# Gated activations moved by DMA to a rounded tile and transposed from there, one chunk later in each pair

## The chip, the cores and the metric

The kernel runs on one core of a Trainium2 chip. The metric is the device time of one execution in microseconds, as the median of several runs. The core has TensorE (matmuls, into PSUM), VectorE (DVE in the profile), ScalarE (ACT), GpSimd (POOL) and SyncE (SP, which here only issues DMAs), and 16 DMA engines.

## What is computed

Two layers of a streaming encoder over 256 frames of width 2048, in float32. Each layer is a token mixer (layer 0: differential attention, layer 1: a spatial-gating MLP) beside a cross-attention into 256 memory tokens, an output projection, and a SwiGLU FFN with 5632 hidden channels:

```
def swiglu(h, w_gate, w_up, w_down):
    return (jax.nn.silu(h @ w_gate) * (h @ w_up)) @ w_down

for i in range(2):
    ...
    x = x + jnp.concatenate([tok, cross], axis=-1) @ w_out
    x = x + swiglu(rms_norm(x, norm_ffn_g[i]), ffn_w_gate[i], ffn_w_up[i], ffn_w_down[i])
```

## The kernel before, in words

**Products.** Every large product is done in float32 from two rounded parts: an operand is split into a high part of the kind float32r (rounded) and a low part, the rest, of the same kind, and high x high, high x low and low x high are added up in PSUM (L607 to L609, L736 to L738). A 512 KB load brings a chunk of weights (256 rows by 512 columns, two tiles) into a ring of four places, `raw`; ScalarE writes `w_hi` (L1036), VectorE `w_lo` (L1474), each three chunks ahead of TensorE (`AHEAD`). A chunk is 12 matmuls of 128x128 by 512 columns.

**FFN.** 11 pairs of blocks of 512 hidden channels (gate and up), 16 chunks each (`plan.seq`: gate, up, gate, up, ...), pairs 1 to 8 in a hardware loop of two pairs a turn, then two halves of the down projection. Three times in a pair (units 2, 4, 6, so chunks 4 and 5, 8 and 9, 12 and 13) two chunks are multiplied in seven products instead of eight (`seven_first`, `seven_second`). For that the weights are summed (VectorE, the pair's first sums GpSimd), the sums split by ScalarE (`high_sums`, L1042) and VectorE (`low_sums`, L1501), and the products are collected in four banks, `sums`. `seven_second` starts with three matmuls on a ready operand, waits for the split sums, and before the product that opens `sums[3]`, its tenth matmul, waits for T_free if it is the pair's first.

**The step around the change.** When a pair is done, VectorE adds its gate and up halves (L1742, L1745), ScalarE applies Silu into `y` (L1193), VectorE multiplies with up into `y` (L1731) and raises `y_ready`. `y` holds the 256 frames by 512 channels. At a hook in the following pair TensorE transposes its 8 tiles of 128x128 with the identity `ident` (`transpose4`, L663), in float32, into `sums[2]` and `sums[3]` of that pair; ScalarE writes the high part of the result (`high_part`, L1084), VectorE the low part (`low_part`, L1599), which raises T_free. The down projection reads both at its end. `GATE_HOOK = 3` is the chunk of the pair ahead of which that stands: TensorE runs it ahead of chunk 3's matmuls, ScalarE and VectorE ahead of the splits that they do at step 3, those of chunk 6 (`early`).

**Order.** Each engine has a hand-written program; what stands earlier in it is done first. At step c of a pair ScalarE and VectorE split chunk c + 3. ScalarE's order from step 0 of a pair: w_hi of chunk 3; Silu (the event of step 0); w_hi of chunk 4; w_hi of chunk 5 (half, one tile), high sums; the hidden tile's high part; w_hi of chunk 6. VectorE's: w_lo 3; additions and y; w_lo 4; w_lo 5 (half); low sums; the hidden tile's low part; w_lo 6; w_lo 7; the second sums. SyncE loads chunk n when chunk n - 4 is split. ScalarE also issues DMAs: in pair 0 it spills the stream x_res to DRAM in four transfers (L1410), in the first down half it fetches it back (L1417), at steps 1, 3, 5 and 7; at the end it stores the output (L1376, L1455).

Of the kernel before, what the change touches and what calls it, by code (L numbers as in the profile page):

```python
# [19 lines left out]
F32 = mybir.dt.float32  # L20
F32R = mybir.dt.float32r
ALU = mybir.AluOpType
ACT = mybir.ActivationFunctionType
AX = mybir.AxisListType

P = 128
D = 2048
SEQ = 256
TOK = SEQ // P
MEM = 256  # L30
BLOCK = 512
# [11 lines left out]
HPB = BLOCK // HD  # L43
# [78 lines left out]

MIX_PLACE = {2: 2, 4: 0, 6: 1}
MIX_SPLIT = (4, 6, 2)
GATE_HOOK = 3
PAIR_CHUNKS = 2 * IN_CHUNKS
TAIL_UNITS = 4
DOWN = (Plan(DOWN_CHUNKS, (4, 6, 9, 11, 14, 16, 19)), Plan(DOWN_CHUNKS, (5, 7, 10, 12, 15, 17), TAIL_UNITS))
# [101 lines left out]
def trunk(nc, x, mem, rel_bias, norm_mix_g, norm_mem_g, norm_ffn_g, mem_w_kv, mem_q_norm_g,  # L230
# [4 lines left out]
    with ctx:  # L235
        sem = lambda name: ctx.enter_context(nc.semaphore(name))
        sb = lambda name, shape, dt=F32: ctx.enter_context(nc.sbuf_tensor(name, shape, dt))


        guest = ExitStack()  # L240
# [25 lines left out]
        mix_lo2 = guest.enter_context(nc.sbuf_tensor("mix_lo2", [P, 4, P], F32R))  # L266
        guest.close()
        mem_kT = sb("mem_kT", [P, 2, MEM_HEADS, MEM])
        mem_v = sb("mem_v", [P, 2, TOK, BLOCK])
        y = sb("y", [P, TOK, BLOCK])  # L270
        ident = sb("ident", [P, P])
        cols = sb("cols", [P, ROWS])
        rstd = sb("rstd", [P, 6, TOK])
        ssq = sb("ssq", [P, TOK, QT])
# [155 lines left out]
        partial_made = sem("partial_made")  # L430
        gate_summed = sem("gate_summed")
        x_spilled = sem("x_spilled")
        x_fetched = sem("x_fetched")
        first_hi = sem("first_hi")

# [1 line left out]


        def per_turn(pairs):
            return dict(chunk=PAIR_CHUNKS * pairs, t=pairs, y=pairs, split_t=2 * pairs, evac=pairs, sq=0, sums=0, pow=0,  # L440
                        step=(2 * len(GATE_UP.sevens) + 1) * pairs, seven=len(GATE_UP.sevens) * pairs, partial=pairs,
                        gate=TOK * pairs, mix=0)
        assert PAIR_CHUNKS % RING == 0
# [9 lines left out]
        def wait(engine, sem, value):  # L453

            if not isinstance(value, int) or value > 0:
                engine.wait_ge(sem, value)

        def ktile(banks, a):

            return bank[banks + a // 2][:, (a % 2) * SEQ:(a % 2 + 1) * SEQ]  # L460
# [123 lines left out]
        def _(pe):  # L584
# [65 lines left out]
            def transpose4(tile, loaded=None):  # L650

                if loaded is not None:
                    pe.wait_ge(loaded, 16)
                else:
                    tally.add("y")
                    pe.wait_ge(y_ready, tally.at("y"))
                wait(pe, T_free, tally.at("t"))
                wait(pe, s_free, asked["diff_scores"])
                wait(pe, exp_done, asked["cross_scores"])
                wait(pe, at_copied, asked["transposed"])  # L660
                for a in range(HPB):
                    for t in range(TOK):
                        last = nc.tensor.transpose(ktile(t_banks[0], a)[:, t * P:(t + 1) * P], tile(t, a), ident[:, :])  # L663
                last.then_inc(transposed, 1)
                tally.add("t")

            def y_tile(t, a):
                return y[:, t, a * P:(a + 1) * P]

# [15 lines left out]
            def after(kind, j):  # L685

                if kind in ("mem_keys", "keys", "queries", "cross", "hidden", "outputs", "cross_out"):
                    transpose4(y_tile)
                elif kind == "stream":
                    transpose4(tile_of(x_res, j))  # L690
                elif kind == "final":
                    pe.wait_ge(x_final, j + 1)
                elif kind == "collected":
                    pe.wait_ge(y0_copied, tally.at("partial"))
                    pe.wait_ge(partial_made, tally.at("partial"))
                elif kind in ("mem_values", "values", "spatial"):
                    tally.add("evac")
                    pe.wait_ge(evacuated, tally.at("evac"))
                    if kind == "spatial" and j < 2:
                        spatial_weights(j)  # L700
# [263 lines left out]
            for layer, blocks in enumerate((A_BLOCKS, B_BLOCKS)):  # L964
                for b, (kind, j, _) in enumerate(blocks):
                    steps, hook = layer_steps(layer, b, lambda at: cross_step(layer, at), diff_step)
                    previous += outputs_due(layer, b)

                    run_block(previous, stream_T, IN_CHUNKS, ((0,) if layer == 0 else (6,)) if b == 0 else (), steps, hook)
                    previous = [(kind, j)]  # L970

                if layer == 0:

                    previous += [("outputs", QT - 2)]
                    bases = (2 * parity[0], 2 * (parity[0] ^ 1))
                    for i, (b, c) in enumerate(TAIL_CHUNKS):
                        diff_step(QT - 1, i, tail_steps)
                        if i == HOOK + 1:
                            for p in previous:
                                after(*p)  # L980
                        product(mixer_T, (bases[b], bases[b] + 1), c, OUT_ORDER, c == 0, False, (0, OUT_SPARE) if b == 0 else ())
                    diff_step(QT - 1, 2 * OUT_EARLY, tail_steps)


                    wait(pe, s_free, HEADS)
                    t_banks[0] = O_BANKS
                    bases += (T_BANKS,)
                    for i, (b, c) in enumerate(END_CHUNKS):
                        if i == END_TRANSPOSE:
                            after("outputs", QT - 1)  # L990
                        if i in END_SUM_T:
                            after("stream", END_SUM_T.index(i))
                        product(mixer_T, (bases[b], bases[b] + 1), c, OUT_ORDER, c == 0, c == OUT_CHUNKS - 1,
                                (OUT_EARLY,) if b == 0 else ())
                    t_banks[0] = T_BANKS
                    previous = [("stream", 2)]
                    first = 3
                else:
                    first = 0
                for j in range(first, QT):  # L1000
                    run_block(previous, mixer_T, OUT_CHUNKS, (0, OUT_EARLY) if j == 0 else (), order=OUT_ORDER)
                    previous = [("stream", j)]

                banks = (2 * parity[0], 2 * (parity[0] ^ 1))
                run_pair(0, plan_of(0), stream_T, buffers(0), banks, {HOOK: previous}, fresh=True)
                hidden = {GATE_HOOK: [("hidden", 0)]}
                with pe.Fori(0, (LATE - 2) // TURN_PAIRS) as turn:
                    tally.enter(turn)
                    for pair in (1, 2):
                        run_pair(pair, plan_of(pair), stream_T, buffers(pair), banks, hidden)  # L1010
                    tally.leave((LATE - 2) // TURN_PAIRS)
                for pair in range(LATE - 1, PAIRS):
                    run_pair(pair, plan_of(pair), stream_T, buffers(pair), banks, hidden)
                run_pair(PAIRS, DOWN[0], hidden_T, down_sums[0], banks, hidden, fresh=True)
                if layer == 0:
                    events = {HOOK: [("stream", 0)], DOWN_NEXT: [("stream", 1)],
                              DOWN_DONE_T: [("collected", 0), ("stream", 2)]}
                else:
                    events = {DOWN_NEXT: [("final", 1)]}
                run_pair(PAIRS + 1, DOWN[1], hidden_T, down_sums[1], banks, events, fresh=True, end=(layer == 1))  # L1020
                parity[0] ^= 1
                previous = [("stream", QT - 1)]
# [3 lines left out]
        def _(act):  # L1026
# [160 lines left out]
            def take_pair(layer):  # L1187

                scrap_free()
                for t in range(TOK):  # L1190
                    tally.add("gate")
                    act.wait_ge(gate_summed, tally.at("gate"))
                    last = nc.scalar.activation(y[:, t, :], partial[:, 2 * t, :], ACT.Silu, scale=factor(act, (N_FFN0, N_FFN1)[layer], t))  # L1193
                last.then_inc(evacuated, 1)
# [146 lines left out]

            act.wait_ge(consts, 1)
            nc.scalar.activation(lam[:, 5:6], halves[:, 0:1], ACT.Copy)
            act.wait_ge(cols_ready, 1)
            memory_piece(0)
            act.wait_ge(raw_loaded[0], 16)
# [31 lines left out]
            for layer, blocks in enumerate((A_BLOCKS, B_BLOCKS)):  # L1378
# [42 lines left out]
                    events.setdefault(c, []).append(lambda j=j: spill(j))  # L1421
                run_pair(0, plan_of(0), buffers(0), banks, events, GATE_UP_HIGH)

                def hidden_events(hidden):
                    return {0: [lambda: take_pair(layer)],
                            GATE_HOOK: [lambda: stage2("hidden", layer, hidden)]}

                with act.Fori(0, (LATE - 2) // TURN_PAIRS) as turn:
# [701 lines left out]
```

## Time and profile before

| | |
|---|---|
| median of 3 runs | 2350.67 us (2350.33 to 2351.11) |
| the profiled execution | 2351.09 us |
| its span, first to last instruction | 2349.2 us |
| granted TensorE clock, mean | 1.000 of full speed |
| TensorE busy | 2342.0 us |
| VectorE busy | 1782.8 us |
| ScalarE busy | 1254.4 us |
| GpSimd busy | 171.2 us |
| DMA | 449.54 MB, 191 GB/s |

The first four rows say how long one execution takes and that the clock was full throughout; the others how long each engine was at work within it. A timeline row shows the start and length of an instruction, or of a run of equal ones (x8), in us from the span's start. TensorE's matmuls overlap, so their cost is the distance from one start to the next, and not their length.

### The profile page before, as it was taken

How to read it: one execution, taken by the hardware profiler on the slowest of the kernel's cores; microseconds unless marked ns; L12 is line 12 of the kernel's file. 1: busy time of each engine (PE TensorE's matmuls, PEld its weight loads, DVE VectorE, ACT ScalarE, POOL GpSimd, SP SyncE). 2: the span in 40 equal slices, each digit the busy share in tenths (PEclk: the TensorE clock that was granted, in tenths of full speed). 3: DMA queues.
4: the chain of work that ended last, by engine and by line, in shares of the span. 5: the costliest groups of instructions: out<-in, count | busy, mean ns of one | idle time of the engine just before them, and what ended most of it. 6: DMA issues, size and time to landing. Idle time of an engine off the chain costs nothing.

```text
span 2349.2 us, 29254 instructions
## 1 busy us (share of the span) xinstructions
PE 2342.0 (100%) x10548; PEld 1897.8 (81%) x10548; DVE 1782.8 (76%) x2181; ACT 1254.4 (53%) x1558; POOL 171.2 (7%) x120
## 2 busy tenths in 40 slices
PE   9999999999999999999999999999999999999999
PEld 7888888888788888888888888888888888888887
DVE  6555666656988888889898546655988888889887
ACT  7645555545655555555555554444655555555453
POOL 1000110000011121000000000000111011100000
PEclk9999999999999999999999999999999999999999
DMA  8665555556666666667556755556666665666664
GB/s 265 209 185 152 161 162 162 161 165 203 206 193 188 200 188 195 196 196 225 191 193 194 237 157 169 176 175 200 204 202 185 198 192 187 198 197 227 199 205 157
DMA packets 235044, 449.54 MB, mean 191 GB/s; under 512 B 14893, under 2 KB 19122, under 8 KB 234674
## 3 DMA queue, kind: packets, MB, share of 16 engines
q1 hardware_dynamic: 224274, 430.01, 58.9%
q10 hardware_dynamic: 10656, 18.00, 2.2%
q8 instruction: 72, 1.18, 0.2%
q14 instruction: 42, 0.34, 0.1%
HBM read 441.64 MB, written 6.32 MB: 191 GB/s over the span
## 4 chain that ended last, share of the span: by engine, by line
PE 98%; ACT 1%; DVE 1%; issue 0%; DMA 0%; SPq 0%; POOL 0%; ACTq 0%; DVEq 0%
PE bank L609 25%; PE bank L607 25%; PE bank L608 25%; PE bank L736 6%; PE bank L738 6%; PE bank L737 6%; PE bank L663 2%; PE bank L858 1%; PE bank L883 0%; PE bank L628 0%; ACT w_hi L1036 0%; PE bank L712 0%; PE bank L832 0%; PE bank L807 0%; DMA raw<-in_mem_w_kv_dram 0%
## 5 line engine op out<-in xcount | busy, mean ns | idle before, releaser
L1474 DVE TENSOR_TENSOR w_lo<-raw,w_hi 128x1024 fp32r<-128x1024 f32 (+1 forms) x816 | 958.2, 1188 | 493.3 <-ACT w_hi L1036 492.0
L1036 ACT ACTIVATE w_hi<-raw 128x1024 fp32r<-128x1024 f32 (+1 forms) x815 | 815.7, 1010 | 776.9 <-PE bank L609 722.0
L607 PE MATMUL bank<-w_hi,hT_hi 128*128 128x512 f32 x1600 | 638.7, 399 | 0.0
L609 PE MATMUL bank<-w_hi,hT_lo 128*128 128x512 f32 x1600 | 635.3, 397 | 0.0
L608 PE MATMUL bank<-w_lo,hT_hi 128*128 128x512 f32 x1600 | 630.9, 394 | 0.0
L607 PE MATMUL bank<-w_hi,aT_hi 128*128 128x512 f32 x912 | 363.5, 399 | 0.0
L609 PE MATMUL bank<-w_hi,aT_lo 128*128 128x512 f32 x912 | 360.6, 395 | 0.0
L608 PE MATMUL bank<-w_lo,aT_hi 128*128 128x512 f32 x912 | 359.4, 394 | 0.0
L608 PEld LDWEIGHTS bank<-w_lo,hT_hi 128*128 128x128 f32 x1600 | 300.7, 188 | 71.7
L609 PEld LDWEIGHTS bank<-w_hi,hT_lo 128*128 128x128 f32 x1600 | 300.4, 188 | 71.3
L607 PEld LDWEIGHTS bank<-w_hi,hT_hi 128*128 128x128 f32 x1600 | 300.5, 188 | 69.7
L609 PEld LDWEIGHTS bank<-w_hi,aT_lo 128*128 128x128 f32 x912 | 171.2, 188 | 41.9
L608 PEld LDWEIGHTS bank<-w_lo,aT_hi 128*128 128x128 f32 x912 | 171.3, 188 | 40.5
L607 PEld LDWEIGHTS bank<-w_hi,aT_hi 128*128 128x128 f32 x912 | 171.3, 188 | 40.1
L1042 ACT ACTIVATE aT_hi<-sum_raw 128x2048 fp32r<-128x2048 f32 x52 | 99.5, 1914 | 75.6 <-DVE sum_raw L1494 75.6
L1501 DVE TENSOR_TENSOR aT_lo<-sum_raw,aT_hi 128x2048 fp32r<-128x2048 f32 x52 | 119.0, 2289 | 8.4 <-ACT aT_hi L1042 8.4
L2058 POOL TENSOR_TENSOR sum_raw<-raw 128x1024 f32<-128x1024 f32 x16 | 38.5, 2406 | 575.5 <-DMA raw<-in_ffn_w_up_dram 575.5
L2086 POOL TENSOR_TENSOR pow_out<-pow_in,halves 128x8 f32<-128x8 f32 (+1 forms) x16 | 40.8, 2552 | 396.6 <-DVE pow_in L1541 396.6
L736 PE MATMUL bank<-aT_hi,mix_hi 128*128 128x512 f32 x174 | 69.1, 397 | 0.0
L737 PE MATMUL bank<-aT_lo,mix_hi 128*128 128x512 f32 x174 | 68.8, 395 | 0.0
L738 PE MATMUL bank<-aT_hi,mix_lo 128*128 128x512 f32 x174 | 68.6, 394 | 0.0
L2086 POOL TENSOR_TENSOR rstd<-pow_in,halves 128x2 f32<-128x2 f32 x6 | 6.0, 1008 | 757.6 <-DVE pow_in L1541 757.6
(220 smaller groups left out, 2446.8 us busy)
## 6 DMA issues: line engine op xcount, KB each, us to landing
raw<-in_ffn_w_gate_dram SPq DMA_DIRECT2D x176, 512.0 KB, 3.8
raw<-in_ffn_w_up_dram SPq DMA_DIRECT2D x176, 512.0 KB, 4.5
raw<-in_ffn_w_down_dram SPq DMA_DIRECT2D x176, 512.0 KB, 4.5
raw<-in_a_w_in_dram SPq DMA_DIRECT2D x104, 512.0 KB, 3.8
raw<-in_b_w_in_dram SPq DMA_DIRECT2D x72, 512.0 KB, 3.8
raw<-in_a_w_out_dram SPq DMA_DIRECT2D x40, 512.0 KB, 3.7
raw<-in_b_w_out_dram SPq DMA_DIRECT2D x40, 512.0 KB, 3.8
raw<-in_mem_w_kv_dram SPq DMA_DIRECT2D x32, 512.0 KB, 4.7
```

Of the source, the lines that this page charges most:

```text
L607: nc.tensor.matmul(o, hi[:, k, rows], w_hi[:, slot, a, :], start=(first and a == 0), stop=False)
L608: nc.tensor.matmul(o, hi[:, k, rows], w_lo[:, slot, a, :], start=False, stop=False)
L609: last = nc.tensor.matmul(o, lo[:, k, rows], w_hi[:, slot, a, :], start=False, stop=(last_one and a == CHUNK_KT - 1))
L663: last = nc.tensor.transpose(ktile(t_banks[0], a)[:, t * P:(t + 1) * P], tile(t, a), ident[:, :])
L736: nc.tensor.matmul(o, hi, weight_hi, start=first, stop=False)
L737: nc.tensor.matmul(o, hi, weight_lo, start=False, stop=False)
L738: return nc.tensor.matmul(o, lo, weight_hi, start=False, stop=last_one)
L1036: nc.scalar.activation(w_hi[:, slot, 0:tiles], raw[:, slot, 0:tiles], ACT.Copy).then_inc(hi_ready, 1)
L1042: nc.scalar.activation(weights[0], weights[2][:, :, :], ACT.Copy).then_inc(sums_hi, 1)
L1474: nc.vector.tensor_tensor(w_lo[:, slot, 0:tiles], raw[:, slot, 0:tiles], w_hi[:, slot, 0:tiles].bitcast(F32), ALU.subtract).then_inc(chunk ...
L1501: nc.vector.tensor_tensor(lo, total[:, :, :], hi.bitcast(F32), ALU.subtract).then_inc(sums_split, 1)
L2086: nc.gpsimd.tensor_tensor(dest, pow_in[:, q % 2, 0:count], halves[:, 0:count], ALU.pow).then_inc(pow_given, 1)
```

## The change

The 8 transposes of each pair's gated activations take their data from `y_tiles`, a tile of the kind float32r, with an identity of that kind, `ident_r`, which ScalarE copies once at the start. ScalarE moves `y` into `y_tiles` with two DMAs, one for each 128 frames, in its event of step 1 (`MOVE_HOOK`), behind a wait for `y_ready`; the bits aren't changed. TensorE waits for the landing of both (`y_moved`). The hook moves from 3 to 4 on all three engines. This holds for the calls in pairs 1 to 10 and for the one in the first down half, in both layers: 22 calls. All other transposes stay as they are.

```diff
-GATE_HOOK = 3
+GATE_HOOK = 4
+MOVE_HOOK = 1
...
         mem_kT = sb("mem_kT", [P, 2, MEM_HEADS, MEM])
+        y_tiles = guest.enter_context(nc.sbuf_tensor("y_tiles", [P, TOK, BLOCK], F32R))
+        guest.close()
         mem_v = sb("mem_v", [P, 2, TOK, BLOCK])
...
+        ident_r = sb("ident_r", [P, P], F32R)
...
+            def transpose_moved():
+
+                tally.add("y")
+                tally.add("moved", TOK)
+                pe.wait_ge(y_moved, tally.at("moved") * 16)
+                wait(pe, T_free, tally.at("t"))
+                for a in range(HPB):
+                    for t in range(TOK):
+                        last = nc.tensor.transpose(ktile(t_banks[0], a)[:, t * P:(t + 1) * P].bitcast(F32R),
+                                                   y_tiles[:, t, a * P:(a + 1) * P], ident_r[:, :])
+                last.then_inc(transposed, 1)
+                tally.add("t")
...
-                hidden = {GATE_HOOK: [("hidden", 0)]}
+                pe.wait_ge(ident_rounded, 1)
+                hidden = {GATE_HOOK: [("moved", 0)]}
...
+            nc.scalar.activation(ident_r[:, :], ident[:, :], ACT.Copy).then_inc(ident_rounded, 1)
...
+                def move_y():
+
+                    act.wait_ge(y_ready, tally.at("y", 1))
+                    for t in range(TOK):
+                        act.dma_start(y_tiles[:, t, :].bitcast(F32), y[:, t, :]).then_inc(y_moved, 16)
+
                 def hidden_events(hidden):
-                    return {0: [lambda: take_pair(layer)],
+                    return {0: [lambda: take_pair(layer)], MOVE_HOOK: [move_y],
                             GATE_HOOK: [lambda: stage2("hidden", layer, hidden)]}
```

## Rows read from the trace of the kernel before

**Rows 1.** The page: busy time of TensorE; the chain that ended last, by engine

```profile
PE 2342.0 (100%) x10548; PEld 1897.8 (81%) x10548; DVE 1782.8 (76%) x2181; ACT 1254.4 (53%) x1558; POOL 171.2 (7%) x120
...
PE 98%; ACT 1%; DVE 1%; issue 0%; DMA 0%; SPq 0%; POOL 0%; ACTq 0%; DVEq 0%
```

**Rows 2.** Timeline of TensorE, pair 2: start, length, line, tiles

```profile
655.32 0.40 PE L607 MATMUL bank<-w_hi,hT_hi 128*128 128x512 f32 x1
...
663.72 1.04 PE L663 MATMUL bank<-ident,y 128*128 128x128 f32 x8
664.51 0.48 PE L607 MATMUL bank<-w_hi,hT_hi 128*128 128x512 f32 x1
664.83 0.40 PE L608 MATMUL bank<-w_lo,hT_hi 128*128 128x512 f32 x1
```

**Rows 3.** Timeline of TensorE, start of the kernel, 256-column matmuls

```profile
8.12 1.12 PE L628 MATMUL bank<-w_hi,aT_lo 128*128 128x256 f32 x8
9.08 1.12 PE L628 MATMUL bank<-w_lo,aT_hi 128*128 128x256 f32 x8
```

**Rows 4.** Weight loads of L663 and L607: ns min/median/max, first and last start

```profile
L663 PEld LDWEIGHTS bank<-ident,y x352: 138/140/144, 45.3 to 2116.6; 128*128 128x128 f32 x176
...
L607 PEld LDWEIGHTS bank<-w_hi,hT_hi x1600: 186/188/192, 106.5 to 2106.6; 128*128 128x128 f32 x178
```

**Rows 5.** Timeline of TensorE, pair 2, chunk 5's second part

```profile
668.80 0.40 PE L736 MATMUL bank<-w_hi,mix_hi 128*128 128x512 f32 x1
...
670.89 0.40 PE L736 MATMUL bank<-aT_hi,mix_hi 128*128 128x512 f32 x1
```

**Rows 6.** Timeline of VectorE and ScalarE, pair 2; in brackets idle time before

```profile
660.68 1.57 ACT L1036 ACTIVATE w_hi<-raw 128x1024 fp32r<-128x1024 f32 x2
661.38 1.41 DVE L1731 SCALAR_TENSOR_TENSOR y<-partial,rstd,y 128x512 f32<-128x512 f32 x2 [0.19 <-DVE partial L1745]
662.15 1.91 ACT L1042 ACTIVATE aT_hi<-sum_raw 128x2048 fp32r<-128x2048 f32 x1
...
664.45 2.28 DVE L1501 TENSOR_TENSOR aT_lo<-sum_raw,aT_hi 128x2048 fp32r<-128x2048 f32 x1
...
666.65 1.28 DVE L1599 TENSOR_TENSOR aT_lo<-bank,aT_hi 128x512 f32 x2
...
667.85 2.35 DVE L1474 TENSOR_TENSOR w_lo<-raw,w_hi 128x1024 fp32r<-128x1024 f32 x2
```

**Rows 7.** Timeline: pair start (PE) and y (DVE), first and last of 20 pairs

```profile
611.11 0.39 PE L607 MATMUL bank<-w_hi,hT_hi 128*128 128x512 f32 x1
618.42 1.41 DVE L1731 SCALAR_TENSOR_TENSOR y<-partial,rstd,y 128x512 f32<-128x512 f32 x2 [0.19 <-DVE partial L1745]
...
2064.03 0.40 PE L607 MATMUL bank<-w_hi,hT_hi 128*128 128x512 f32 x1
2069.59 1.42 DVE L1731 SCALAR_TENSOR_TENSOR y<-partial,rstd,y 128x512 f32<-128x512 f32 x2
```

**Rows 8.** DMAs of ScalarE: issue ns min/median/max, landing us; busy time and DMA share, windows

```profile
L1455 ACTq DMA_DIRECT2D out_dram<-x_res x2: 351/352/352, 2345.0 to 2346.4; - x2
DMA to landing us min/median/max: 2.3/2.4/2.4
...
L1410 ACTq DMA_DIRECT2D x_dram<-x_res x8: 520/581/611, 570.9 to 1648.6; - x8
DMA to landing us min/median/max: 3.7/5.1/6.4
...
662.30:665.00 2.70, 2.70 (x17) 2.31 (x16) 2.70 (x4) 1.86 (x2) 0.00 (x0) 1.00 0.00 0
```

**Rows 9.** Timeline of TensorE, pair 1: the transposes, idle time before them

```profile
620.18 1.06 PE L663 MATMUL bank<-ident,y 128*128 128x128 f32 x8 [0.50 <-DVE y L1731]
```

More of the change, by code:

```diff
@@ L432, in trunk @@
         x_spilled = sem("x_spilled")
+        ident_rounded = sem("ident_rounded")
+        y_moved = sem("y_moved")
         x_fetched = sem("x_fetched")
@@ L439, in per_turn @@
         def per_turn(pairs):
-            return dict(chunk=PAIR_CHUNKS * pairs, t=pairs, y=pairs, split_t=2 * pairs, evac=pairs, sq=0, sums=0, pow=0,
+            return dict(moved=TOK * pairs, chunk=PAIR_CHUNKS * pairs, t=pairs, y=pairs, split_t=2 * pairs, evac=pairs, sq=0, sums=0, pow=0,
                         step=(2 * len(GATE_UP.sevens) + 1) * pairs, seven=len(GATE_UP.sevens) * pairs, partial=pairs,
@@ L688, in after @@
                     transpose4(y_tile)
+                elif kind == "moved":
+                    transpose_moved()
                 elif kind == "stream":
```

## The prediction

> **What bounds the kernel now.** First the page's busy times and its chain: TensorE is busy for the whole span, and the chain of work that ended last runs over it for 98% [rows 1]. So what counts is TensorE's own time plus each wait that it would newly have. The other engines have slack, but in a fixed order: what they must deliver by a given chunk is a deadline, and the change moves deadlines.
>
> Second, TensorE's timeline around one call of the transposes (pair 2 of the first FFN) [rows 2]. The pair begins at 655.32; I call that T0 and count from there. Three chunks of 12 matmuls fill 8.40, so a 512-column matmul of the rounded kind takes 0.2333. Then 8 transposes come at 663.72, and the second matmul behind them starts at 664.83. Without the transposes it would have started at 663.72 + 0.23 = 663.95, so the 8 cost 0.88, or 0.110 each.
>
> Third, the deadlines behind that call. Chunk 5's second part starts at 668.80, and its tenth matmul, the first that goes into a bank in which the transposed tiles stood, at 670.89, which is T0 + 15.57 [rows 5]. It waits on T_free. Now T_free comes when VectorE has written the low part: 666.65 + 1.28 = 667.93, T0 + 12.61 [rows 6]. The slack is 3 us.
>
> **The change, part by part.** It touches 11 calls in each layer, 22 in all, 176 transposes.
>
> (a) Transposes of the rounded kind. No row shows a 128-column one. Nearest are the 256-column matmuls of that kind: 8 in 9.08 - 8.12 = 0.96, 0.120 each [rows 3]. With 0.2333 for 512 columns this makes a line of 0.443 ns per column and 7 ns more, at 128 columns 0.063. Bounds: 0.057 (that line without its offset) and, nothing gained, 0.110; a jump of the cost per column below 256 is rival 4. I take 0.063: both rows lie on a line with hardly an offset, and the weight load of today's transposes is the short one, 140 ns beside 188 for the matmuls [rows 4]. 8 then cost 0.50 in place of 0.88, 0.38 less in a call: 22 x 0.38 = 8.4 us if nothing else were late.
>
> Behind the rows, a rule: the Trainium skill, "TensorE: Matmul & The Clock Gate", section "LDWEIGHTS (loading the stationary operand)", gives a weight load as columns / 1.2 in ns, so 107 ns for 128. If loads follow each other at that pace, no transpose comes more often and (a) brings nothing. Today's 0.110 agrees with that as well as with two passes over the data; no row separates them. The same result stands among the rivals (2).
>
> (b) The move. In its event of chunk 1 ScalarE now waits for y_ready and issues two transfers of 256 KB, SBUF to SBUF. Today it doesn't wait there: it goes from w_hi of chunks 4 and 5 straight into the high part of the weight sums, at 662.15 [rows 6]. y ends at 661.38 + 1.41 = 662.79, T0 + 7.47 [rows 6]. Over the 20 pairs that have this chain (pairs 1 to 10 of both layers) this end, Y, is 7.52 on the mean; the first is 618.42 + 1.41 - 611.11 = 8.72, the last 6.98 [rows 7].
> Issue: 0.35 for 256 KB to DRAM, 0.52 to 0.61 for 512 KB in the FFN [rows 8]. I take 0.35 each, by size; above, 0.6; nothing below, since each transfer has to be issued.
> Landing: 2.3 to 2.4 from the issue for 256 KB, 3.7 the least and 5.1 the median for 512 KB beside weight loads [rows 8]. The DMA engines are empty from 662.3 to 665.0, where most of the move's data goes [rows 8], so I take the second landing near the lower end, Y + 3.5, T0 + 11.0. TensorE wants it at T0 + 11.2, after four chunks. So it is hidden by 0.2, in pairs with a late y not quite, but (c) ends later anyway. Ends: Y + 2.7 (0.35 + 2.35) and Y + 5.3.
>
> (c) What queues behind the wait. On ScalarE: w_hi of chunk 5, half a tile, then the high part of the sums. On VectorE, behind these: the low part of the sums, then w_lo of chunk 6 and, since the hook moved from 3 to 4, only then the low part of the hidden tile, which gives T_free. From Y on [rows 6]:
> 0.70 for two issues; 0.51 for the half w_hi (the two at 660.68 fill 1.47 until the next starts, a whole one 0.96 of it); 1.91 high part of the sums; 2.20 low part of the sums (664.45 to 666.65); 1.15 w_lo of chunk 6 (two fill 2.35, less the overlap); 1.28 low part of the hidden tile; 0.15 for three handovers between engines. Sum 7.90. TensorE restarts 0.35 after the event that it waits for (y ends at 619.83, the transposes start at 620.18) [rows 7, 9]: its tenth matmul can start at Y + 8.25.
> Against this stands the deadline with the cheaper transposes: 11.20 + 0.50 + 1.40 (six matmuls, chunk 4) + 2.10 (nine) = T0 + 15.20. Y + 8.25 is 15.77 on the mean. T_free is then late in nearly all pairs: of the slack of 3 us, 2.8 went with the hook's place (it comes one chunk later on VectorE, with w_lo before it), the rest with the wait.
>
> The sum: the later of 15.20 and Y + 8.25, over the 20 pairs, makes 315.6. Today it is 15.58 in 19 of them and 16.24 in the first, whose transposes wait 0.50 for y [rows 9]: 312.3. So 3.3 more. The calls in the first down half have their sums four chunks later and no such deadline, and gain 0.38 each: -0.8. In all +2.6 us. The 8.4 us gained on TensorE are taken back, and a little more.
>
> (d) At nothing: the copy of the identity on ScalarE is one small instruction ahead of the first tile, and TensorE's wait for it is long met; y_tiles lies on the first layer's memory values, dead by then. In the two calls of the down half the fetch of x_res is issued behind the move, about 1 us later; it is due chunks later. VectorE runs up to 1.8 us later than now behind chunk 5; by the same durations the pair's second sums are done about T0 + 23.5 and due at 24.6. If that cover of 1 us is gone, each tenth of it costs 2 us in all.
>
> The profiled execution took 2351.09 at a span of 2349.2, the median is 2350.67; I apply the sum to the median: 2353.3.
>
> **The rivals.**
> 1. The wait on ScalarE is dearer (slower than before): if an issue takes 0.6, as in the FFN's 512 KB transfers [rows 8], T_free with the restart is Y + 8.75 and the same sum gives +12.6: 2363.2. It decides from 0.40 per issue on, where the sum passes +4.7. For it: the FFN's own issues. Against: 256 KB took 0.35. Chance 0.22.
> 2. The change doesn't do what it is named for: a rounded transpose costs 0.110. The deadline stays at 15.58, and T_free with the restart passes it in 14 of the 20 pairs: +4.6, 2355.3. Chance 0.15, half on each side of the +4.7.
> 3. The chain is shorter and T_free mostly met. With 0.6 less from Y to T_free (a w_lo or a handover that I took too long, or a y that comes earlier) the sum gives -6.4, with no wait at all -9.0 (0.66 of it the first pair's present wait): 2342 to 2344. For it: Y differs by 1.7 between pairs without any change [rows 7], and the estimate has seven terms. Chance 0.25.
> 4. Below 256 columns a rounded column costs four times as much: 0.234 a transpose, 1.87 for 8, the deadline at 16.57, later than T_free, and +21.5: 2372. No row for it, but no row under 256 columns either. Chance 0.04.
> 5. The second transfer lands at the loaded median, Y + 5.3. The transposes start at T0 + 12.8, the tenth matmul at 16.97: +26, 2377. It decides from Y + 4.2 on. Against: the empty DMA engines [rows 8]. Chance 0.04.
> The forecast as summed: 0.30.
>
> **How the numbers follow.** A measurement of this kernel can tell about 0.2% from no change, 4.7 us. The forecast and half of rival 2 are within that: 0.37. Rival 3 is faster: 0.25. Rivals 1, 4, 5 and the other half of 2: 0.38. The range takes in rivals 1 to 3 with the bounds of the issue, 2343 to 2366, and leaves out 4, 5 and the ends of 1 and 3, some 0.2.
>
> **What the profile would show.** (a): the second matmul behind the 8 starts 0.73 after the first transpose, not 1.11. (b): two issues at Y, 0.35 each, the second landing about 3.5 from the first issue; no idle TensorE ahead of the transposes. (c): TensorE idle in chunk 5's second part, ahead of its tenth matmul, 0.1 to 0.9 in most pairs and 1.8 in the first, ended by VectorE's low part of the hidden tile; on VectorE the order sums, w_lo, hidden. The prediction is wrong if that idle time is absent (3), if it stands ahead of the transposes (5), or if waits appear at the second or third sums of a pair (d).

## The result

| | median | range | runs |
|---|---|---|---|
| before | 2350.89 us | 2350.33 to 2351.20 | 4 |
| changed | 2362.05 us | 2360.97 to 2364.05 | 4 |

The changed kernel is slower: ratio 1.0048, 95% interval 1.0036 to 1.0060. That is 11.2 us. The time lies inside the range on record (2343 to 2366), but not at the forecast of 2353.3, which was within the 4.7 us that the prediction counts as no change: it lies near the 2363.2 of the first rival. One execution of a kernel further down (the wait alone) took 10514 us, and it is left out of that kernel's ratio.

One correction to the description: the hardware loop of two pairs a turn runs over pairs 1 to 6; pairs 7 to 10 are written out. Nothing in the sums hangs on it.

### The profile page after: what moved, and what is told of

Its sections match the earlier page's. It is cut to its first block and busy times, and to the rows that moved or that the text cites. A ratio compares the mean times of both kernels' runs of the same rounds, so it can differ in the third digit from the quotient of the medians.

```text
span 2359.7 us, 29283 instructions
## 1 busy us (share of the span) xinstructions
PE 2344.7 (99%) x10548; PEld 1892.6 (80%) x10548; DVE 1784.2 (76%) x2181; ACT 1250.4 (53%) x1559; POOL 171.5 (7%) x120
## 5 line engine op out<-in xcount | busy, mean ns | idle before, releaser
L1530 DVE TENSOR_TENSOR aT_lo<-sum_raw,aT_hi 128x2048 fp32r<-128x2048 f32 x52 | 119.2, 2292 | 26.2 <-ACT aT_hi L1064 26.2
```

The source lines that it names most:

```text
L1530: nc.vector.tensor_tensor(lo, total[:, :, :], hi.bitcast(F32), ALU.subtract).then_inc(sums_split, 1)
```

## The profile after

The page of the changed kernel: busy time, the DMA queues (packets, MB, share) and, from the trace, TensorE's waits (us in total, times, longest). Before, TensorE's busy time was 2342.0 [rows 1].

```profile
PE 2344.7 (99%) x10548; PEld 1892.6 (80%) x10548; DVE 1784.2 (76%) x2181; ACT 1250.4 (53%) x1559; POOL 171.5 (7%) x120
...
q10 hardware_dynamic: 16992, 29.54, 3.7%
...
PE bank L757 <- DVE aT_lo L1628: 6.3, 14, 0.7
PE bank L757 <- DVE hT_lo L1530: 1.8, 2, 1.2
```

ScalarE's queue q10 moved 18.00 MB before; 44 transfers of 256 KB are the rest. TensorE has two new waits, and both end with VectorE: 14 times with the low part of the hidden tile (L1628, T_free), as the prediction said, and twice, once a layer, with the low part of a weight sum in the first down half (L1530), which it did not say. The view leaves out short waits: by the starts of the matmuls T_free is late in 18 of the 20 pairs.

Pair 2 on TensorE, which answers to [rows 2, 5]; T0 is 655.34:

```profile
655.34 0.39 PE L613 MATMUL bank<-w_hi,hT_hi 128*128 128x512 f32 x1
...
666.54 0.80 PE L681 MATMUL bank<-ident_r,y_tiles 128*128 128x128 f32 x8
667.17 0.46 PE L757 MATMUL bank<-w_hi,hT_hi 128*128 128x512 f32 x1
667.47 0.39 PE L758 MATMUL bank<-w_lo,hT_hi 128*128 128x512 f32 x1
...
670.49 0.39 PE L759 MATMUL bank<-aT_hi,hT_lo 128*128 128x512 f32 x1
670.96 0.50 PE L757 MATMUL bank<-aT_hi,mix_hi 128*128 128x512 f32 x1
671.29 0.40 PE L758 MATMUL bank<-aT_lo,mix_hi 128*128 128x512 f32 x1
```

The transposes start at 11.20, on time. The second matmul behind them starts 0.93 after the first transpose; 0.93 + 0.01 less one normal step of 0.23 makes 0.71 for the 8, 0.088 each (0.110 before). Then the tenth matmul of chunk 5 starts 0.47 after the ninth instead of 0.23, and the one behind it 0.33 after that: the restart costs 0.10 more, and in all 20 pairs. No idle time in brackets stands at 670.96, because the listed lengths of matmuls overlap; the starts tell it.

Pair 2 on VectorE and ScalarE, which answers to [rows 6] (start, length, line, tiles; in brackets idle time before):

```profile
661.12 1.41 DVE L1760 SCALAR_TENSOR_TENSOR y<-partial,rstd,y 128x512 f32<-128x512 f32 x2 [0.19 <-DVE partial L1774]
662.57 1.12 ACTq L1451 DMA_DIRECT2D y_tiles<-y  x2
663.81 0.63 ACT L1058 ACTIVATE w_hi<-raw 128x512 fp32r<-128x512 f32 x1 [2.35 <-issue]
664.35 1.90 ACT L1064 ACTIVATE aT_hi<-sum_raw 128x2048 fp32r<-128x2048 f32 x1
666.28 2.29 DVE L1530 TENSOR_TENSOR aT_lo<-sum_raw,aT_hi 128x2048 fp32r<-128x2048 f32 x1 [1.11 <-ACT aT_hi L1064]
668.49 1.22 DVE L1503 TENSOR_TENSOR w_lo<-raw,w_hi 128x1024 fp32r<-128x1024 f32 x1
669.62 1.28 DVE L1628 TENSOR_TENSOR aT_lo<-bank,aT_hi 128x512 f32 x2
```

This is the chain of the prediction, term by term. y ends at 662.53. ScalarE then issues two transfers for 1.12 and starts its next copy at 663.81; it was idle for 2.35. The high part of the sums starts at 664.35 instead of 662.15, VectorE's low part at 666.28 instead of 664.45, then w_lo, then the hidden tile, to 670.90. T_free is 8.37 behind y, and TensorE's tenth matmul starts 0.06 behind that.

The transfers themselves (issue ns min/median/max; landing from the issue, us), beside [rows 8]:

```profile
L1451 ACTq DMA_DIRECT2D y_tiles<-y x44: 472/572/629, 618.8 to 2124.3; - x44
...
DMA to landing us min/median/max: 2.3/2.5/2.8
```

The first lands 2.3 and the second 3.15 behind y. That is before TensorE asks for them, except in two pairs with a late y.

The first down half of layer 0, which begins at 1049.88:

```profile
1067.97 0.64 ACT L1058 ACTIVATE w_hi<-raw 128x512 fp32r<-128x512 f32 x1 [1.97 <-DMA raw<-in_ffn_w_down_dram]
1068.03 1.23 DVE L1520 TENSOR_TENSOR down_raw<-raw 128x1024 f32<-128x1024 f32 x1 [0.89 <-issue]
...
1074.14 2.28 DVE L1530 TENSOR_TENSOR hT_lo<-down_raw,hT_hi 128x2048 fp32r<-128x2048 f32 x1
...
1076.48 0.50 PE L757 MATMUL bank<-hT_hi,mix_hi 128*128 128x512 f32 x1 [1.24 <-DVE hT_lo L1530]
```

Here the two engines stand and wait for weights: ScalarE 1.97 for a load. Before, VectorE began this half's first sums 15.2 behind the start of the half (1062.44 of 1047.25), now 18.15. The low part then ends at 1076.42, and TensorE has waited 1.24. Where the lateness comes from stands on ScalarE's DMA queue, in the kernel before and in the changed one:

```profile
1051.21 0.59 ACTq L1417 DMA_DIRECT2D x_res<-x_dram  x1
1056.73 0.56 ACTq L1417 DMA_DIRECT2D x_res<-x_dram  x1
...
1056.46 1.12 ACTq L1451 DMA_DIRECT2D y_tiles<-y  x2
1057.68 0.58 ACTq L1440 DMA_DIRECT2D x_res<-x_dram  x1
1058.55 0.56 ACTq L1440 DMA_DIRECT2D x_res<-x_dram  x1
```

The first fetch of x_res went out 3.96 behind the start of the half; now it stands behind the wait for y and both issues and goes out at 7.80. The second one follows 0.87 later, where they were 5.52 apart. The load that ScalarE waits for is issued at 10.83 instead of 8.85, because the split of the chunk four before it is late, and lands 7.2 from its issue instead of 5.7.

## The experiments

My theory: ScalarE, which waits for y and then issues, delivers the weight sums late; VectorE's low part of the hidden tile, moved behind w_lo by the later hook, comes after the tenth matmul of chunk 5 is due. Rivals: the hook's place alone; the wait alone; the moved bytes; the transposes. Each kernel was timed in five rounds beside the kernel before, in three sets. The median of the kernel before was 2351.4 us in the first (the hook alone, one issue, VectorE's order, the move on SyncE), 2351.1 in the second (four issues, float32 transposes, rounded transposes alone, the down half) and 2351.0 in the third (the wait alone, one issue on SyncE, float32 transposes on SyncE). Each ratio is to the kernel before of the same set. The changed kernel's 2362.05 is from none of them, so a difference to it is uncertain by some 0.5 more. A "call" is one of the 22.

### The hook alone

```diff
 (kernel before)
-GATE_HOOK = 3
+GATE_HOOK = 4
```

> The kernel before with the hook at chunk 4 and nothing else: no move, float32 transposes. My theory (the loss comes from ScalarE, which is held from y on and so delivers the weight sums late, and the later hook only takes away the slack): nothing holds ScalarE, the low sums end at T0 + 11.4 as before, w_lo of chunk 6 at 12.6, the hidden low part and T_free at about 14.3, before the tenth matmul of chunk 5 at 15.6; 2351 +- 1.5, no idle TensorE in chunk 5. Rival (the hook's place alone makes T_free late): a wait of 0.3 to 0.6 us ahead of the tenth matmul here too, 2357 to 2362.

Measured: 2350.83 us, ratio 0.9998 (0.9989 to 1.0007). VectorE in pair 2, which begins at 654.52:

```profile
663.29 2.28 DVE L1501 TENSOR_TENSOR aT_lo<-sum_raw,aT_hi 128x2048 fp32r<-128x2048 f32 x1
665.50 1.22 DVE L1474 TENSOR_TENSOR w_lo<-raw,w_hi 128x1024 fp32r<-128x1024 f32 x1
667.66 1.29 DVE L1599 TENSOR_TENSOR aT_lo<-bank,aT_hi 128x512 f32 x2 [0.95 <-ACT aT_hi L1084]
```

T_free comes at T0 + 14.4 (668.95), and no call waits. VectorE even waits 0.95 itself. The hook's place takes 1.8 us of the slack of 3 in this pair, 1.7 on the mean of the 20, and costs nothing alone.

### The wait alone

The hook at 4, float32 transposes from y, and ScalarE waits for y at step 1 without issuing anything.

```diff
 (kernel before, GATE_HOOK = 4)
-                    return {0: [lambda: take_pair(layer)],
+                    return {0: [lambda: take_pair(layer)], 1: [lambda: act.wait_ge(y_ready, tally.at("y", 1))],
```

> The kernel before with the hook at 4 and ScalarE waiting for y at step 1, without any transfer: the wait without the issues. Float32 transposes from y. In the changed kernel T_free comes 8.4 behind y, of which the issues are 1.12 and a gap: here 7.2, T0 + 14.7 on the mean, ahead of the tenth matmul at 15.6 in all pairs with y before 8.3. My theory (wait, issues and the later hook are needed together; none is enough alone): 2351.0 to 2352.0, a wait at most in each layer's first pair. Rival (the held sequencer costs by the wait alone): 2354 or more.

Measured: 2351.58 us, ratio 1.0002 (0.9993 to 1.0011). In the profile the tenth matmul is late by 0.1 in one pair. T_free comes 7.2 behind y, on the mean at T0 + 14.6, 0.2 later than with the hook alone. The wait and the hook together fit into the slack.

### One issue in place of two, and four

```diff
 (changed kernel; one transfer)
-                    for t in range(TOK):
-                        act.dma_start(y_tiles[:, t, :].bitcast(F32), y[:, t, :]).then_inc(y_moved, 16)
+                    act.dma_start(y_tiles[:, :, :].bitcast(F32), y[:, :, :]).then_inc(y_moved, 16)
```

> The changed kernel with the two transfers of y joined into one of 512 KB. In the changed kernel the two issues take 0.47 and 0.62 us and a gap, 1.12 in all. My theory (every tenth of a microsecond on ScalarE between y and the weight sums is paid in each pair whose T_free is late, 16 to 18 of 20): one issue takes 0.55 to 0.6, T_free comes 0.5 to 0.55 earlier, the time falls by 8 to 9 us to 2353 - 2354. Rival (the bytes moved or the wait for y cost, not the issues): unchanged, 2361 to 2362.

Measured: 2353.87 us, 8.2 less than the changed kernel's 2362.05, as expected; ratio to before 1.0011 (1.0002 to 1.0020). Bytes and wait are those of the changed kernel. The one issue took 0.50 in pair 2; y ends at 662.98 there, and the next copy starts 0.64 behind it:

```profile
661.56 1.42 DVE L1759 SCALAR_TENSOR_TENSOR y<-partial,rstd,y 128x512 f32<-128x512 f32 x2 [0.19 <-DVE partial L1773]
663.01 0.50 ACTq L1450 DMA_DIRECT2D y_tiles<-y  x1
663.62 0.63 ACT L1058 ACTIVATE w_hi<-raw 128x512 fp32r<-128x512 f32 x1 [1.73 <-DVE y L1759]
```

So the chain is 0.64 shorter (1.28 before that copy in the changed kernel), and 0.64 us of ScalarE's time in a call were worth 8 us. T_free is late in 10 of the 20 pairs instead of 18, which is why it isn't 20 x 0.64. The bytes didn't cost these 8 us.

```diff
 (changed kernel; four transfers of 128 KB)
                     for t in range(TOK):
-                        act.dma_start(y_tiles[:, t, :].bitcast(F32), y[:, t, :]).then_inc(y_moved, 16)
+                        for h in range(2):
+                            cols_ = slice(h * 2 * P, (h + 1) * 2 * P)
+                            act.dma_start(y_tiles[:, t, cols_].bitcast(F32), y[:, t, cols_]).then_inc(y_moved, 16)
```

> The changed kernel with the move of y issued as four transfers of 128 KB in place of two of 256 KB: the suspected cost doubled, the bytes the same. My theory (issue time on ScalarE is paid in nearly every pair): four issues take 1.9 to 2.3 us in place of 1.12, each pair's T_free 0.8 to 1.2 later in 20 pairs: 2378 to 2386. Rival (bytes or the wait for y): 2362.

Measured: 2424.13 us, ratio 1.0322: 62 more than the changed kernel where 16 to 24 were expected. Three mechanisms are in it, not one. The waits of TensorE, the issue and landing row, and three windows of pair 2 (length; busy of PE, PEld, DVE, ACT, POOL; clock; DMA share; GB/s):

```profile
PE bank L681 <- DMA y_tiles<-y: 47.3, 22, 2.7
...
L1453 ACTq DMA_DIRECT2D y_tiles<-y x88: 472/622/625, 618.6 to 2184.5; - x88
DMA to landing us min/median/max: 1.9/3.1/4.6
...
665.00:668.00 3.00, 3.00 (x14) 2.40 (x14) 0.89 (x2) 1.24 (x2) 0.00 (x0) 1.00 0.67 146
...
672.00:673.00 1.00, 1.00 (x4) 0.81 (x3) 1.00 (x2) 1.00 (x2) 0.00 (x0) 0.50 0.00 0
...
675.00:677.00 2.00, 2.00 (x10) 1.62 (x9) 1.93 (x3) 0.24 (x1) 0.00 (x0) 0.96 0.86 232
```

The issues took 2.43 in pair 2, a little over the 1.9 to 2.3 expected. But the third and the fourth transfer were issued at the time of a weight load, 1.2 and 1.8 behind y (the load at 1.3), and landed 5.7 and 6.1 behind it (4.5 and 4.2 from their issue, against 1.9 for the first): TensorE waited ahead of the transposes in all 22 calls, 47.3 in total. Whether the load did it or their being third and fourth on their queue, no run separates. That is the fifth rival, which the changed kernel meets only in two pairs, by 0.3 at most. And behind such a stretch, of about 2 us, TensorE's granted clock fell from 1.00 to 0.50 (2.4 to 1.2 GHz) in 14 of the 22 calls; in pair 2 matmuls then start 0.43 apart from 672 on and 0.23 from 675 on. From the transposes to the tenth matmul of chunk 5 it is 5.8 us in such a call and 4.3 in the others, so the lower clock cost 1.6 a call, 22 us in all. The wait for T_free is gone in every pair: the transposes themselves are later. So this run confirms the issue time and can't serve as a doubled price of it.

### VectorE's order

VectorE alone goes back to hook 3: the hidden tile's low part before w_lo of chunk 6.

```diff
 (changed kernel, vector engine)
-                            GATE_HOOK: [lambda: stage2("hidden", layer, hidden)]}
+                            GATE_HOOK - 1: [lambda: stage2("hidden", layer, hidden)]}
...
-                                 early=(GATE_HOOK,))
+                                 early=(GATE_HOOK - 1,))
```

> The changed kernel with VectorE alone at hook 3: it writes the hidden tile's low part before w_lo of chunk 6 again, TensorE and ScalarE stay at hook 4. ScalarE is held as long as in the changed kernel. My theory (the chain from y through the sums and w_lo to T_free is what TensorE waits for): T_free comes at about T0 + 14.5 in place of 15.7, the waits in chunk 5 vanish in nearly all pairs, w_lo of chunk 6 comes at 15.7, still ahead of 16.8; the 0.17 us of a call that the rounded transposes save come through: 2348 to 2351. Rival (ScalarE's delay hurts by another way, or the moved bytes do): 2358 or more.

Measured: 2353.35 us, ratio 1.0008 (0.9999 to 1.0017), 8.7 less than the changed kernel; 2.4 more than the upper end expected. TensorE's waits:

```profile
PE bank L757 <- DVE hT_lo L1530: 2.3, 2, 1.3
...
PE bank L681 <- DMA y_tiles<-y: 0.9, 2, 0.5
```

The T_free waits are gone, ScalarE being held as long as ever. What is left are the down half's two waits, 2.3, which the expectation forgot, and two late landings in the first pairs, 0.9. They make 3.2 of the 3.9 between the middle of the range and the measured time. The rest lies outside the span that a profile shows: here the time is 2.5 to 3.0 above the span in 9 of 11 executions, with the hook alone it is 1.8 to 1.9 in all. No trace shows why.

### Who issues

The wait for y and both transfers go to SyncE, between the loads of the pair's chunks 7 and 8 (and at the same place of the first down half); ScalarE has neither.

```diff
 (changed kernel, sync engine, inside the loop over pairs 1 to 10)
                     for c in range(IN_CHUNKS):
                         for w in (ffn_w_gate, ffn_w_up):
+                            if c == 4 and w is ffn_w_gate:
+                                move_y()
                             load(...)
...
 (scalar engine)
-                    return {0: [lambda: take_pair(layer)], MOVE_HOOK: [move_y],
+                    return {0: [lambda: take_pair(layer)],
```

> The changed kernel with the move waited for and issued by SyncE, between the loads of chunks 8 - 1 and 8 of the pair, in place of ScalarE; same transfers, same hook. My theory (ScalarE's held sequencer is the cause): the high sums start at T0 + 6.7 again, T_free at 14.4, no wait in chunk 5; 22 calls save 0.17 each, 2347 to 2348, faster than both kernels. SyncE waits for y between two loads that lie 5 us apart, so no load is late. Rival (the move's own traffic delays the weights): loads land later than 3.8 and 4.5 on the median, 2355 or more.

Measured: 2348.00 us, ratio 0.9986 (0.9977 to 0.9995): faster than both kernels. ScalarE, SyncE and VectorE in pair 2, which begins at 655.09:

```profile
661.62 1.90 ACT L1079 ACTIVATE aT_hi<-sum_raw 128x2048 fp32r<-128x2048 f32 x1
...
662.30 1.11 SPq L583 DMA_DIRECT2D y_tiles<-y  x2
663.66 0.40 SPq L536 DMA_DIRECT2D raw<-in_ffn_w_gate_dram  x1
...
668.01 1.29 DVE L1637 TENSOR_TENSOR aT_lo<-bank,aT_hi 128x512 f32 x2 [0.66 <-ACT aT_hi L1121]
```

The two issues take 1.11 there too, but behind them waits only a load, which in this pair goes out 1.4 behind y, against 1.3 before. T_free comes at T0 + 14.2. The down half's waits are gone as well, and the first fetch goes out 3.96 behind the start of that half again.

> The kernel with the move on SyncE, now as one transfer of 512 KB. With two transfers the second landed 3.05 us behind y, one of 512 KB issued by ScalarE landed at 3.0. No wait is left in the pairs but one ahead of the transposes in each layer's first pair, so my theory expects no change by more than 0.5 us: 2347.5 to 2348.5. Rival (issues or packets of the move still cost somewhere): 2345 to 2347.

One transfer in place of two, on SyncE: 2347.33 us, ratio 0.9985 (0.9976 to 0.9994), not to be told from 2348.00. Off ScalarE the second issue costs nothing that shows.

### The transposes

Three kernels price the rounded transposes. First, the changed kernel with y_tiles of float32 and `ident`:

```diff
-                        last = nc.tensor.transpose(ktile(t_banks[0], a)[:, t * P:(t + 1) * P].bitcast(F32R),
-                                                   y_tiles[:, t, a * P:(a + 1) * P], ident_r[:, :])
+                        last = nc.tensor.transpose(ktile(t_banks[0], a)[:, t * P:(t + 1) * P],
+                                                   y_tiles[:, t, a * P:(a + 1) * P], ident[:, :])
```

> The changed kernel with its 8 transposes a call in float32 again; move, waits and hook kept. In the changed kernel 8 rounded ones cost 0.71 us, 8 in float32 0.88. My theory (TensorE waits for T_free in most pairs, so cheaper transposes only lengthen the wait): only the three or four pairs whose T_free is met lose up to 0.2 each; 2362.0 to 2363.0, within 1 us of the changed kernel. Rival (the transposes' gain of 22 x 0.17 is there, and something else costs 15 us): 2365.8.

Measured: 2361.84 us, ratio 1.0043 (1.0029 to 1.0057): as the changed kernel. T_free is late in 15 of its 20 pairs. The same edit with the move on SyncE:

> The kernel with the move on SyncE, its transposes in float32 again. No T_free wait is left there, so here the rounded transposes' gain must show in full: 22 x 0.17 = 3.7 us slower than with rounded ones at 2348.0, 2351.7. (On ScalarE's queue the same edit moved the time by less than 0.5.) Rival (the move on SyncE brings the gain by itself): 2348.

Measured: 2351.05 us, ratio 1.0001 (0.9992 to 1.0010), so 3.05 more than the 2348.00 with rounded ones (3.4 if each is set against the kernel before of its own set), where 3.7 was expected. The saving is there when nobody takes it back, and gone when T_free is late. Last, the kernel before with nothing but rounded transposes, at hook 3:

```diff
 (kernel before, with the rounded tile and transposes)
-                    last = nc.vector.scalar_tensor_tensor(y[:, t, :], ups[t], ...
+                    last = nc.vector.scalar_tensor_tensor(y_tiles[:, t, :], ups[t], ...
```

> The kernel before with the rounded transposes alone: VectorE writes the gated activations straight into the rounded tile, no move, hook 3. It leaves out the activations' low part, since they are rounded on the way. My theory (a rounded transpose comes every 0.088 us in place of 0.110, and the hook at 3 has 3 us of slack): 22 calls save 0.17 each, 3.7 us in all: 2347 to 2347.6 beside 2350.9 for the kernel before. Rival (there is no gain at the transposes, the 0.17 comes back behind them): 2351.

Measured: 2346.68 us, ratio 0.9982 (0.9973 to 0.9991), 4.4 less than before, 0.7 more than the 3.7 of the transposes. In the profiles 0.7 is the first pair of layer 0: there y ends at T0 + 7.70 instead of 8.72, and the transposes don't wait for it. This kernel leaves out the activations' low part; it is a price, no replacement.

### The down half

The two calls in the down halves as before (float32, hook 3, no move), the other 20 changed.

```diff
 (changed kernel, tensor engine; scalar and vector engine likewise)
-                run_pair(PAIRS, DOWN[0], hidden_T, down_sums[0], banks, hidden, fresh=True)
+                run_pair(PAIRS, DOWN[0], hidden_T, down_sums[0], banks, {GATE_HOOK - 1: [("hidden", 0)]}, fresh=True)
```

> The changed kernel with the call in the first down half as before (float32, hook 3, no move), the 20 calls in the pairs changed. In the changed kernel TensorE waits there 1.2 us in layer 0 and 0.6 us in layer 1 for the low part of that half's first weight sums. My theory (the move and the later hook push VectorE's work of that half back, and it has less slack than I took): these waits vanish, 2 us less: 2359.5 to 2360.5. Rival (they come from the pairs before): 2362.

Measured: 2359.61 us, ratio 1.0036 (1.0023 to 1.0050), 2.4 less than the changed kernel, and no wait for L1530's successor is left there. So both down waits belong to the change in that half. The other kernels narrow it down: with VectorE alone at the old hook the waits are still there (2.3), with one issue too (2.2); with the hook at 4 and the wait for y but no transfer there is none, and none with the same bytes issued by SyncE. As far as these kernels tell, it takes the wait and the move together on ScalarE's queue, ahead of the fetch.

## Why the prediction was right or wrong

**The bound and the deadline: right.** TensorE bounds; the deadline that broke is the tenth matmul of chunk 5, at T_free, ended by VectorE's low part of the hidden tile, in the order sums, w_lo, hidden.

**(a) The rounded transpose: right in kind, the gain too high.** 0.088 where 0.063 was taken, inside the bounds 0.057 to 0.110. A call saves 0.17, not 0.38; 3.7 us in all, not 8.4. The deadline is then T0 + 15.41, not 15.20. The line through 256 and 512 columns doesn't hold down to 128. The weight load of 107 ns that the Trainium skill gives ("TensorE: Matmul & The Clock Gate", section "LDWEIGHTS (loading the stationary operand)") is no floor on the distance either: the trace lists these loads with 137 to 144 ns, one ahead of each of the 8, and in pair 2 those of the last seven started 82 to 87 ns apart; the measurement decides.

**(b) The issue: mis-sized, and this is the step that turned "no change" into slower.** 0.35 each was taken from two stores at the very end, 0.6 kept as rival 1. Measured were 0.47 for the first and 0.62 for the second: 1.12, and 0.16 around them, where 0.70 and part of 0.15 for handovers were taken. Size did not set the time: one transfer of 512 KB took 0.47 too. The row of the FFN was the nearer one; why the second issue is dearer than the first no run shows. With every other term as measured and the issues at 0.35, the sum below gives +3.5, inside the 4.7; with 1.12 it gives +10.1. The landing was taken at Y + 3.5, measured Y + 3.15; right, and hidden as said but in two pairs.

**(c) The chain: right in its terms.** From Y: issues and gaps 1.28, half w_hi 0.54, high part 1.90 and 0.03 to the handover, low part 2.21, w_lo 1.13, hidden low part 1.28: 8.37, against 7.90 on record. The restart was wrong: it was taken at 0.35, and it is 0.06 ahead of the tenth matmul and 0.10 behind it. These 0.29 too much hid more than half of the 0.42 that the issues were short of.

How the slack was shared out was wrong too. On record the hook's place takes 2.8 of the 3 us and the wait the rest. The mean place of T_free over the 20 pairs is T0 + 12.7 in the kernel before, 14.3 with the hook alone, 14.6 with the wait as well, 15.8 with the two issues: 1.7 for the hook, 0.2 for the wait, 1.3 for the issues and what stands around them. The deadlines are 15.56 and, with rounded transposes, 15.4, so it takes the issues to bring the mean past them.

**The sum with the measured terms.** The later of 15.41 and Y + 8.43, with Y as it was in the changed kernel (mean 7.47), makes 318.0 over the 20 pairs; the starts read from the trace make 318.0 too. Before it was 311.9. So 6.1, and 20 x 0.10 for the restart's second part: 8.1. The down halves: 1.39 + 0.10 and 0.77 + 0.10 of late starts, less 2 x 0.17, make 2.0. In all 10.1, where the spans differ by 10.5 (2359.7 and 2349.2) and the medians by 11.2. The sum on record has a slip of 0.2: its own terms, 20 x 15.77, make 315.4 and not 315.6.

**(d) The down half: wrong.** It was costed at nothing with the words that the fetch of x_res is issued about 1 us later and due chunks later. It was issued 3.84 later, because it stands behind the wait for y and not only behind the issues, and so ran into the second fetch (they took 5.6 and 8.1 to land instead of 4.6 and 6.4). VectorE and ScalarE also split chunks later there, and SyncE loads a chunk only when the one four before is split: the load that ScalarE waited for was issued 2.0 later and took 1.6 longer. The cost is 2.0 us net in the trace, 2.4 by the kernel with that half as before. How it divides between the later issue and the fuller DMA queues stays open. What I had not followed is the loop from a late split to a late load. The second and third sums of a pair held, as said.

**The rivals.** Rival 1 decided "from 0.40 per issue on"; at a mean of 0.55 it gave +10.6 by its own slope, and it was right in mechanism and place. That its point is right is in part luck: at 0.55 it has +11.4 in the pairs and -0.8 in the down halves, where +8.1 and +2.0 were measured, and the two errors cancel. 2 was wrong: the kernel with nothing but rounded transposes gained 4.4, and the pair on SyncE's queue differs by 3.05. 3 was wrong (T_free met in 2 of 20), 4 wrong, 5 wrong for this kernel; the kernel with four transfers brought it about. 5 was also summed wrongly: with transposes at T0 + 12.8 its own terms put the tenth matmul at 16.8, not 16.97, and give +23.

## What to carry to other kernels

A DMA isn't free on the engine that issues it: count the wait in front, each issue (about half a microsecond here, more for the second of two), and all that stands behind them in that engine's program, and put the move on a queue where nothing due is behind it. Ask the same of the DMAs that are already there: one that stands behind a new wait and new issues moves by both (3.84 us here). A saving on the bounding engine ahead of a deadline is worth only what the deadline's own slack leaves; work the new slack out for each engine before the saving. When two rows could price a term, take the one from the same stage of the kernel, and when the answer turns within their distance, say so in the forecast.

## What the runs showed of the hardware that I had not expected

- Two transfers of 256 KB from SBUF to SBUF, issued back to back: 0.47 and 0.62 us of issue on ScalarE, 0.47 to 0.52 for one of 512 KB. On SyncE the pair took 1.11. The one of 512 KB landed 3.0 from its issue, the second of two of 256 KB 3.15 behind y.
- 8 rounded transposes of 128 columns with their weight loads: 0.088 us each; in float32 0.110; the rounded matmul of 256 columns 0.120.
- With four transfers TensorE waited ahead of the eight transposes in each of 22 calls. In 14 of them, after 1.7 to 2.6 us, the granted clock was 0.50 behind them and matmuls started 0.43 us apart; in the other 8, after 1.1 to 2.7 us, they went on 0.23 apart. The length of the wait alone doesn't tell the two apart.
- Transfers of 128 KB, third and fourth of a row and issued within 0.7 us of a weight load, landed 4.1 to 4.6 us from their issue; the first and the second landed 1.9 to 2.1 from theirs.
